# A transformer block with an expert layer on one core: another order for the mLSTM scaling, the second load of x and the preparation of the last output weights

## The diff under test

The work is the same; its order and the releases between engines differ. (1) The mLSTM output is scaled in one 128x2048 operation behind `take_gate(22)`, where it was scaled in two halves around the first maxima, and it is multiplied by its gate behind the scaling and later, at the third head. (2) Its transposes move behind the transposes of the fourth head, and the last gate item from there to the third head; the low parts of the branch inputs (`low_y`) move with them. (3) The second load of x moves from between the gate items to behind the four loads that bring the first gates back, ahead of the weight items of the second branch. (4) In the output projection the copy that makes `g_line` moves from before the first additions of x to behind them, and the preparation of the last output item (`I_PQ - 1`), its high part on ScalarE and its low part on VectorE, moves behind the other work of the first half.

```diff
--- before.py
+++ after.py
@@ -551,9 +551,6 @@
                     sp.wait_ge(row_out, 48)
                     sp.dma_start(r_all, acts_dram[0, 0:4, :].rearrange("h t -> (h t)").partition_broadcast(P)
                                  ).then_inc(row_in, 16)
-                if m == 20:
-                    sp.wait_ge(s_ready, MLH)
-                    sp.dma_start(xa3, A["x"].rearrange("(t p) d -> p t d", p=P)).then_inc(xa_in, 16)
                 sp.wait_ge(pre_out, m + 1)
                 sp.dma_start(pre_dram[m // 2, :, (m % 2) * T:(m % 2 + 1) * T],
                              pre_stage[:, (m % 2) * T:(m % 2 + 1) * T]).then_inc(pre_stored[m % 2], 16)
@@ -568,6 +565,7 @@
 
             for p in range(4):
                 load_pre(p)
+            sp.dma_start(xa3, A["x"].rearrange("(t p) d -> p t d", p=P)).then_inc(xa_in, 16)
             for p in range(4, 12):
                 load_item(I_BR + p, (I_BR + p) % 4)
                 load_pre(p)
@@ -980,9 +978,9 @@
             gate_item(22)
 
             def turn_ml():
-                pe.wait_ge(ml_normed, 2)
+                pe.wait_ge(ml_normed, 1)
+                pe.wait_ge(mexp_ready, NH)
                 for h in range(MLH):
-                    pe.wait_ge(mexp_ready, NH - 1 + h // 2)
                     for t in range(TT):
                         ins = turn(bank(h)[:, t * P:(t + 1) * P], y_ml4[:, t, h, :])
                     ins.then_inc(mlT_done, 1)
@@ -998,9 +996,9 @@
                 if h + 2 < NH:
                     mem_scores(h + 2)
                 elif h == 2:
+                    gate_item(23)
+                else:
                     turn_ml()
-                else:
-                    gate_item(23)
                 pe.wait_ge(mpT_out, h + 1)
                 at_least(pe, my_out, h)
                 for m in range(MT):
@@ -1422,12 +1420,13 @@
                 if h + 2 < NH:
                     mem_exp(h + 2)
                 elif h == 2:
-                    for q in range(MLH):
-                        act.wait_ge(mlT_done, q + 1)
-                        act.activation(yT[1][:, q, :], bank(q), ACT.Copy,
-                                       scale=cols[:, C_MLG:C_MLG + 1]).then_inc(mlT_out, 1)
-
-            high_ws(I_G + 25)
+                    high_ws(I_G + 25)
+
+            for h in range(MLH):
+                act.wait_ge(mlT_done, h + 1)
+                act.activation(yT[1][:, h, :], bank(h), ACT.Copy, scale=cols[:, C_MLG:C_MLG + 1]).then_inc(mlT_out, 1)
+
+
             act.wait_ge(mlT_out, MLH)
             act.activation(y_r[:, 4096:6144], y_mlT, ACT.Copy, scale=1.0 / SPREAD).then_inc(y_hi, 1)
             high_w(I_BR + 2, (I_BR + 2) % 4)
@@ -1459,7 +1458,6 @@
                     merged_hi(p - 9)
                 if p < 11:
                     gate_of(p + 1)
-            high_ws(I_OUT + 2)
             merged_hi(3)
             def square_h(b, t):
 
@@ -1468,13 +1466,12 @@
                 return act.activation(junk[:, 0:BANK], h3[:, t, b * BANK:(b + 1) * BANK], ACT.Square,
                                       accum_out=sums[:, c_:c_ + 1])
 
-            for n in range(I_OUT + 3, I_OUT + 7):
+            for n in range(I_OUT + 2, I_PQ):
                 high_w(n, n % 4)
-            for t in range(2):
-                link(square_h(0, t))
-            high_ws(I_PQ - 1)
-            link(square_h(0, 2))
-            square_h(0, 3).then_inc(h_rooted, 1)
+                if n == I_OUT + 6:
+                    for t in range(TT - 1):
+                        link(square_h(0, t))
+                    square_h(0, TT - 1).then_inc(h_rooted, 1)
             link(act.activation(roots[:, 60:61], eps_col[:, :], ACT.Sqrt))
             act.wait_ge(h_factors, 1)
 
@@ -1899,20 +1896,17 @@
             dve.tensor_reduce(sums[:, S_ML:S_H], squares.rearrange("p (g c) -> p g c", c=HD), AX.X,
                               ALU.add).then_inc(ml_squared, 1)
 
+            def scale_ml():
+                y_ = y_ml.rearrange("p (g c) -> p g c", c=HD)
+                dve.wait_ge(ml_factors, 2)
+                link(dve.reciprocal(rstd[:, S_ML:S_H], roots[:, S_ML:S_H]))
+                link(dve.tensor_tensor(y_, y_, spread(rstd[:, S_ML:S_H], 16, HD), ALU.mult))
+
             def gate_ml():
-                dve.wait_ge(ml_factors, 1)
-                link(dve.scalar_tensor_tensor(out=y_ml, in0=y_ml, scalar=SPREAD, in1=ml_o, op0=ALU.mult, op1=ALU.mult))
-
-            def scale_ml(half):
-                y_ = y_ml[:, half * D:(half + 1) * D].rearrange("p (g c) -> p g c", c=HD)
-                dve.tensor_tensor(y_, y_, spread(rstd[:, S_ML + half * 8:S_ML + half * 8 + 8], 8, HD),
-                                  ALU.mult).then_inc(ml_normed, 1)
-
-            gate_ml()
+                dve.scalar_tensor_tensor(out=y_ml, in0=y_ml, scalar=SPREAD, in1=ml_o, op0=ALU.mult,
+                                         op1=ALU.mult).then_inc(ml_normed, 1)
+
             take_gate(21)
-            dve.wait_ge(ml_factors, 2)
-            link(dve.reciprocal(rstd[:, S_ML:S_H], roots[:, S_ML:S_H]))
-            scale_ml(0)
 
 
             def mem_max(h):
@@ -1938,21 +1932,25 @@
 
             mem_max(0)
             mem_max(1)
-            scale_ml(1)
             mem_share(0)
             mem_share(1)
             take_gate(22)
+            scale_ml()
             for h in range(NH):
                 if h + 2 < NH:
                     mem_max(h + 2)
                 elif h == 2:
-                    low_y(0)
-                else:
+                    gate_ml()
                     take_gate(23)
                 dve.wait_ge(my_done, h + 1)
                 dve.tensor_scalar(yT[2][:, h, :], bank(6), SPREAD, None, ALU.mult).then_inc(my_out, 1)
                 if h + 2 < NH:
                     mem_share(h + 2)
+                elif h == 2:
+                    low_y(0)
+
+
+            low_y(1)
 
             def gate_branch(b, i):
                 dve.wait_ge(item_done, b * 4 + (I_BR + i + 1))
@@ -1977,11 +1975,11 @@
                                          in0=merged_r[:, q * D:(q + 1) * D].bitcast(F32), scalar=1.0 - SPREAD,
                                          in1=mergedT[:, q * D:(q + 1) * D], op0=ALU.mult, op1=ALU.add).then_inc(m_lo, 1)
 
-            low_y(1)
-            dve.wait_ge(y_lo, 2)
-            low_y(2)
             for i in range(4):
                 gate_branch(0, i)
+                if i == 1:
+                    dve.wait_ge(y_lo, 2)
+                    low_y(2)
             for i in range(4):
                 gate_branch(1, i)
             for i in range(4):
@@ -1989,8 +1987,6 @@
                 if i >= 1:
                     merged_lo(i - 1)
             merged_lo(3)
-            dve.wait_ge(row_in, 48)
-            dve.tensor_copy(g_line.rearrange("q (k p) -> q k p", p=P), g_row.rearrange("q (p k) -> q k p", k=KD))
             dve.wait_ge(xa_in, 16)
 
             def add_x(b, t):
@@ -2017,14 +2013,14 @@
             dve.wait_ge(item_done, I_OUT + 4)
             for t in range(TT):
                 add_x(0, t)
-            for t in range(2):
-                times_g(0, t)
-            low_w(I_PQ - 1)
-            for t in range(2, TT):
+            dve.wait_ge(row_in, 48)
+            link(dve.tensor_copy(g_line.rearrange("q (k p) -> q k p", p=P), g_row.rearrange("q (p k) -> q k p", k=KD)))
+            for t in range(TT):
                 times_g(0, t)
             dve.wait_ge(h_rooted, 1)
             dve.tensor_scalar(sums[:, S_H + 8:S_H + 12], sums[:, S_H + 4:S_H + 8], 1.0 / (D * SPREAD * SPREAD),
                               EPS / (SPREAD * SPREAD), ALU.mult, ALU.add).then_inc(h_factors, 1)
+            low_w(I_PQ - 1)
 
             def add_last(t):
                 if t < TT - 1:
```

## The computation

```python
xn = _rmsnorm(h, g_mix[l]);  proj = xn @ w_in[l]
...
hm = _rmsnorm(_mlstm(qh, kh, vh, ig, lf), ml_norm_g[l])
y_ml = _merge(hm) * jax.nn.sigmoid(ml_o)
y_mem = _memory_attention(mem_q, memn, w_mem_kv[l], q_norm_g[l], k_norm_g[l])   # QK-norm, softmax
gates = jax.nn.sigmoid(gate_pre + b_gate[l]).reshape(bsz, s, N_BRANCH, D_MODEL)
merged = (gates[:, :, 0] * (y_sb @ w_sb_o[l]) + gates[:, :, 1] * (y_ml @ w_ml_o[l])
          + gates[:, :, 2] * (y_mem @ w_mem_o[l]))
h = h + merged @ w_out[l]
hn = _rmsnorm(h, g_ffn[l])
h = h + _peer(hn, w_peer_q[l], peer_k1[l], peer_k2[l], peer_u[l], peer_v[l])
```

## Where the time went without the edit

| | before |
|---|---|
| time, median of 3 runs | 1476.49 us (1473.84 to 1477.53) |
| the profiled execution's own time | 1473.84 us |
| its span | 1472.1 us, granted clock 1.000 |
| TensorE (PE) busy | 1458.5 us, 99% |
| VectorE (DVE) busy | 1105.7 us, 75% |
| ScalarE (ACT) busy | 740.8 us, 50% |
| GpSimd (POOL) busy | 423.5 us, 29% |
| chain that ended last | PE 85%, DVE 11%, others 1% each or less |

### Profiler output for the unedited kernel

The page is one execution under the profiler, slowest core; times in us unless marked ns, Lnnn a source line. Parts: engine busy times, 40 slices in busy tenths (PEclk is TensorE's granted clock), DMA queues, the critical chain, the costliest instruction groups (busy, mean ns, idle before and its releaser), DMA issues.

```text
span 1472.1 us, 22191 instructions
## 1 busy us (share of the span) xinstructions
PE 1458.5 (99%) x7430; PEld 1203.3 (82%) x7430; DVE 1105.7 (75%) x1897; ACT 740.8 (50%) x935; POOL 423.5 (29%) x188
## 2 busy tenths in 40 slices
PE   8999999999999999999999999999999999999999
PEld 6888777878788888888888888888888888888887
DVE  6777667678779999996999998345666666666665
ACT  7343666377644444444656565444444444444442
POOL 5666434426555787885000000000000000000000
PEclk9999999999999999999999999999999999999999
DMA  6444633438433566666788888888898889898883
GB/s 245 150 143 149 203 128 108 163 107 303 145 127 115 199 217 211 216 217 212 262 314 295 313 295 315 320 291 280 299 296 283 292 286 296 283 295 282 296 285 141
DMA packets 166704, 345.14 MB, mean 234 GB/s; under 512 B 13420, under 2 KB 78956, under 8 KB 164336
## 3 DMA queue, kind: packets, MB, share of 16 engines
q1 hardware_dynamic: 166640, 344.32, 68.9%
HBM read 268.76 MB, written 75.51 MB: 234 GB/s over the span
## 4 chain that ended last, share of the span: by engine, by line
PE 85%; DVE 11%; POOL 1%; ACT 1%; DMA 1%; SPq 0%; issue 0%; POOLq 0%; ACTq 0%
PE ps L1158 31%; PE ps L1149 25%; PE ps L736 10%; PE ps L759 6%; PE ps L1187 4%; PE ps L1030 3%; DVE top_lists L2072 1%; DVE top_lists L2065 1%; POOL u_r L498 1%; PE ps L897 1%; DVE top_in L2066 1%; DVE top_lists L2069 1%; DVE top_lists L2062 1%; DMA w_raw<-in_w 1%; PE ps L695 1%; PE ps L881 1%
## 5 line engine op out<-in xcount | busy, mean ns | idle before, releaser
L1149 PE MATMUL ps<-hT_r,u_r 128*128 128x512 f32 x2048 | 470.6, 390 | 0.1
L1158 PE MATMUL ps<-v_r,w_pairs 128*128 128x512 f32 x2036 | 461.7, 389 | 0.0
L1149 PEld LDWEIGHTS ps<-hT_r,u_r 128*128 128x128 f32 x2048 | 382.7, 188 | 79.8 <-POOL u_r L498 0.5
L1158 PEld LDWEIGHTS ps<-v_r,w_pairs 128*128 128x128 f32 x2036 | 382.1, 188 | 79.4
L462 POOL TENSOR_TENSOR w_r<-w_raw,w_r 128x1024 fp32r<-128x1024 f32 x93 | 237.8, 2562 | 209.6 <-ACT w_r L1268 122.5
L2211 DVE TENSOR_TENSOR v_r<-vraw,v_r 128x1024 fp32r<-128x1024 f32 x128 | 156.9, 1226 | 148.3 <-ACT v_r L1587 148.3
L1587 ACT ACTIVATE v_r<-vraw 128x1024 fp32r<-128x1024 f32 x128 | 135.8, 1061 | 254.1 <-PE ps L1158 249.0
L1534 ACT ACTIVATE act_stage<-ps 128x512 f32<-128x512 f32 x128 | 76.6, 598 | 228.5 <-PE ps L1149 228.4
L498 POOL TENSOR_TENSOR u_r<-uraw,u_r 128x1024 fp32r<-128x1024 f32 x60 | 172.9, 2893 | 46.6 <-ACT u_r L1515 46.3
L1268 ACT ACTIVATE w_r<-w_raw 128x1024 fp32r<-128x1024 f32 x99 | 104.0, 1057 | 121.0 <-PE ps L736 59.0
L736 PE MATMUL ps<-xT_r,w_r 128*128 128x512 f32 x648 | 154.3, 393 | 0.5 <-DVE xT_r L1670 0.5
(11 more groups left out here) (265 smaller groups left out, 1466.7 us busy)
## 6 DMA issues: line engine op xcount, KB each, us to landing
uraw<-in_u SPq DMA_DIRECT2D x128, 512.0 KB, 4.7
vraw<-in_v SPq DMA_DIRECT2D x128, 512.0 KB, 5.1
w_raw<-in_w SPq DMA_DIRECT2D x100, 512.0 KB, 3.4
acts_out<-act_stage SPq DMA_DIRECT2D x128, 256.0 KB, 2.3
gates<-stage SPq DMA_DIRECT2D x16, 2048.0 KB, 7.4
g_in<-gates SPq DMA_DIRECT2D x64, 512.0 KB, 6.6
act_in<-acts_out SPq DMA_DIRECT2D x128, 256.0 KB, 5.2
gates_pre<-pre_stage SPq DMA_DIRECT2D x24, 256.0 KB, 2.4
```

The source lines that it names most:

```text
L1149: ins = pe.matmul(bank(s % 2), u2[s][:, w, k * P:(k + 1) * P], hr4[:, w, k, :], start=i == 0, stop=i == 15, skip_group_check=True)
L1158: ins = pe.matmul(bank(2 * q + h), w2[:, s, w, q * P:(q + 1) * P], v2[s][:, w, h * BANK:(h + 1) * BANK], start=start and w == 0, stop=stop ...
```

## Timing with the edit

| | before | after |
|---|---|---|
| time, median | 1476.01 us (1473.84 to 1477.53, 4 runs) | 1485.51 us (1484.67 to 1486.09, 4 runs) |
| the profiled execution's own time | 1473.84 us | 1484.57 us |
| its span | 1472.1 us, clock 1.000 | 1482.9 us, clock 0.998 |
| TensorE busy | 1458.5 us | 1461.9 us |

The account below looks back on a forecast made before the run. TensorE was taken to bound the kernel from 286 to 395 us. New waits of 1.3 us (memory attention), 4.8 us (branches) and 1.0 us (output projection) sum to 7.1 us, giving 1483.5 us, range 1478.5 to 1487.5.

Parts of the forecast that it names:

- That no work disappears and the change can only add waits on TensorE: From 286 to 395 us: the chain is nearly all products; at most one gap near 300 us, worth tenths, could go.
- nothing behind has slack: Behind the three places of new waits: nothing has slack to hide their sum of 7.1 us.
- The load of x ahead of the weight item: Branches: 2 MB of x delays the second branch's first weight item 6 to 7 us, costing TensorE about 4.8 us.
- The one-piece scaling: Memory attention: scaling costs about 2 x 1.22 us, third maximum starts near 308.2 instead of 306.49; net 1.3 us.
- the first divisions start earlier: Memory attention: brings back some of the about 1.6 us slip, leaving 1.3 us.
- The end of the output projection: Output projection: the 3.38 us copy delays the last item's low part to near 391.8; TensorE wants it near 390.9, 1.0 us.
- The strongest way to no change: x shares transfer engines without delaying the weight item, VectorE has room: time near 1478 us; within 0.3% given 0.25.

## Afterwards

### Why the prediction had the direction right and the sum too low

The kernel became 9.5 us slower because the new order puts waits on TensorE, which was busy 99% of the time before and has no slack to take them. The new waits in the trace of the change sum to 3.12 + 2.28 + 1.60 + 0.45 + 0.61 = 8.06 us, 0.16 us of an old one is gone, and 1.85 us more went where TensorE ran at half the clock behind one of them: 9.75 us, against 10.07 us by the places of its operations. No one part is the cause. Three parts cost about the same when made alone in the kernel before: the load of x moved, 3.6 us; the new order of the memory attention, 3.3 us; one swap on ScalarE, 3.3 us, each with a ratio whose 95% interval lies above 1. They add up to about the whole, though each is known only to within 1.4 to 1.8 us. The fourth part, the later preparation of the last output item, was not made alone: a wait of 0.61 to 0.63 us for its low part stands in all three traces that have the move and in none of the four without it.

- **That no work disappears and the change can only add waits on TensorE** held. So did the statement that nothing behind has slack: the lag of 10.77 us at the query products was still 10.74 us at the last long stretch of products.
- **The load of x ahead of the weight item, said to cost 4.8 us**, held in mechanism and nearly in size, the size by luck. The item was expected to be ready at 343.4, and its high part ended at 343.5, but by two errors that cancel: the 2 MB of x delayed the item by 4.5 us (13.29 us from issue to landing against 8.8) and not by 6 to 7, and the item was issued 2.8 us later than before, since the gate loads ahead of it went out 2.3 us later and x stands between. The branches cost 4.15 us more, of which the load is 3.56 (47.56 us with it, 44.00 us with the load put back). But TensorE arrived at 341.35 and not at 339.3, since the branches had started later than assumed, so the wait was 2.28 us and not 4.1; a stretch at the lower clock, which the prediction did not name, cost 1.85 us more.
- **The one-piece scaling, said to cost 2.44 us and to set TensorE back by 1.3 us**, was mis-sized. It took 3.57 us, the third maximum started at 310.06 and not at 308.2, TensorE waited 3.12 us and started the branches 2.66 us later. The term was taken as twice the time of a half; but the halves ran with GpSimd idle, and the whole ran beside a GpSimd operation of 2.66 us. With that operation held back the whole took 2.29 us. The Trainium skill (GPSIMD Engine Reference, section 1, Specifications) states that GpSimd shares its SBUF interfaces with VectorE, with contention for instructions that have two SBUF inputs, as this one has; the trace agrees, with 3.57 us against 2.29. The prediction also took 0.3 us off a delay of 1.6 us, because the first divisions start earlier. That did not come at this place: with the GpSimd operation held back, the product that waits for the third maximum's copy still started 1.62 us later than before, counted from the same gate item, and the 0.25 us that TensorE gained ahead of it only lengthened its wait to 1.87 us.
- **The end of the output projection, said to cost 1.0 us**, cost 0.90 us, with a wait of 0.61 us for the last low part. This size too is luck: the copy of `g_line` took 1.17 us, not 3.38, and the four multiplications by it took 4.71 us, not four times 0.68, and the two errors nearly cancel.
- **A term was missing.** The prediction, and the description of the change ahead of it, name nothing for one swap that the diff has: on ScalarE the high part of the third output item (`high_ws(I_OUT + 2)`) moves from before the high part of the last quarter of the merged branches (`merged_hi(3)`) to behind it. ScalarE's program runs in order, and the item's high part, which had been ready at 370.1 in the gap before VectorE's last sum, now came behind that sum and ended at 383.3. TensorE waited 1.60 us for it and 0.45 us more for the low part. The first part of the output projection cost 2.36 us in the change; the swap alone, in the kernel before, cost 3.3 us.
- **The strongest way to no change**, that x shares the transfer engines with the item and does not delay it, did not come about: the item landed 13.29 us after its issue, against 8.8 us before, and 1.3 us behind x, about what its 512 KB take at the 412 to 422 GB/s moved from 336 to 342 us (an estimate from these two numbers). The other half of it, VectorE with room for the moved work, did not either: TensorE waited 0.61 us for VectorE's last low part.

The sum was 7.1 us; 9.5 us was measured, and 1485.51 us lies within the range of 1478.5 to 1487.5. By the traces the errors are 1.4 us too little for the scaling, 2.4 us for the missing term, and 0.7 and 0.1 us too much for the load of x and the end: 7.1 + 1.4 + 2.4 - 0.7 - 0.1 = 10.1 us, the 10.07 us of the places. So the time came inside the range although one term was absent and two sizes were near by luck.

The traces give more than the medians, because the profiled execution of the kernel before (1473.84 us) was 2.2 us under the median of 25 executions of that kernel (1476.00 us). With x moved alone, the profiled pair is 5.3 us apart and the medians 3.6 us. The share of the lower clock also differs between executions of one kernel: of the ten with x moved alone, the one with a mean granted clock of 1.000 took 1477.81 us, and the two with 0.995 took 1482.20 and 1483.09 us. What spreads the executions of the kernel before over 5 us was not measured.

### What to carry to other kernels

When an engine's program is reordered, look at each operation that was taken out of a gap: on an engine whose program runs in order it now waits for what the operations ahead of it wait for, and a cheap 1 us operation can become the last to arrive. Where the bound engine is 99% busy, sum the new waits at its own operations, and count a transfer moved into a queue as a delay of the transfer behind it: here 2 MB delayed the landing of the next item by 4.2 us when moved alone (13.0 us after its issue) and by 4.5 us in the change. Take the duration of a moved VectorE operation from rows where GpSimd does at that time what it will do at the new place.

### What was not expected of the hardware

- **A VectorE operation can take longer beside GpSimd.** The 128x2048 multiplication took 3.57 us beside a GpSimd operation, in all three traces that have the two together, and 2.29 us in the one where they were kept apart. The copy of `g_line` took 3.38 us where GpSimd was busy from 376.9 to 385.1 us and 1.17 us where it ran between two GpSimd operations. The second pair is from two places in two kernels, so it is a hint and not an experiment.
- **A short wait of TensorE can cost more than itself.** The granted clock was at the lower level, 0.50, behind waits of 2.28 us (in the change), 3.06 us (load of x moved alone), 2.25 us with 0.68 us shortly before it (the swap alone) and 3.12 us (the new order of the memory attention alone); in the change 32 products then took 9.16 instead of 7.31 us. But it is not certain: the wait of 3.12 us in the whole change left the clock at 1.00, and with that wait shortened to 1.87 us the clock fell to 0.50, and nothing was gained at the first output products. No run here shows what decides it.
